# Causal depthwise convolution on TensorE: blocks of 16 phases by 8 channels, or of 32 phases by 4 channels in two column groups

## The chip, the cores and the metric

One Trainium2 chip, all eight NeuronCores, one program. Each core has its own prompt of 2048 tokens and 16 sample tokens; the weights are the same for all. The metric is the device time in microseconds of the slowest core.

## What is computed

One layer of a hybrid decoder (width 1024, bf16 arithmetic, f32 in and out). Both branches read the same normalised input; only what matters here is kept:

```python
h = rmsnorm(x)
a_val, a_gl, a_gate, b_u, b_v, b_gate = split(h @ w_in, 6)        # 1024 columns each
a_in   = a_val * sigmoid(a_gl)                                    # GLU
a_conv = depthwise_conv_valid(concat([buf, a_in]), conv_w) + b    # causal, 31 taps, per channel
a_out  = silu(layernorm(a_conv)) * silu(a_gate)                   # mean and variance over 1024 channels
vn     = layernorm(b_v)
b_out  = b_u * (tril(w_s) @ vn + b_s) * silu(b_gate)              # per head, in chunks of 128 positions
y      = rmsnorm(x + concat([a_out, b_out]) @ w_out)
```

The last 30 rows of `a_in` are an output too. Prompts start from a buffer of zeros.

## The kernel before

The kernel is written engine by engine, each with its own queue in program order and hand-placed semaphores. Accumulators are four PSUM tiles of 128x1024 f32 ("pairs"), handed out in turn (`Pairs.take`): TensorE may write a tile only when the reader named at its previous use has released it. So TensorE runs at most four steps ahead of the engines that read its results.

The stages, in TensorE's order:

- **Start, gates.** x is normalised and transposed to `xT` (features by tokens); `gate` (a helper `feature_major`, L373) makes the gate of branch A into `mixA`.
- **Convolution input**, four rounds `c2` of 256 channels, nine steps `u` each (`conv_in`, L418). A prompt step takes phases 2u and 2u+1 of 16: the stationary operand is `xT[:, k, 2u+j:SEQ:16]`, the 128 tokens of one phase (one of each block of 16 tokens), the moving operand 256 gate columns and 256 value columns, eight contraction steps. Step 8 does the 16 sample tokens, as four column groups of 32 output partitions (L411). ScalarE takes the tanh (L652), VectorE multiplies into `X` (L886).
- **Convolution.** SyncE transposes `X` by DMA into `XT` (L1395): rows are 16 phases by 8 channels, columns are blocks of tokens. For 8 groups of 8 channels, `conv` (L432) does three matmuls a group, one each for the block itself and the two blocks before it, with `T`, a band matrix that VectorE builds from the taps (`conv_matrix`, L900, eight instructions of 128x384). `conv_out` (L918) adds the bias and writes `Y`. There are 16 such steps. Those of round c2 run between the input steps of round c2+1; the last four between value tiles.
- **Value tiles** (`v_tile`, L458, 17 of them, tile 16 the samples as four column groups, L445). VectorE takes mean and variance from PSUM (`v_stats`, L932 to L938), GpSimd the power -1/2 (L1258, L1351), ScalarE writes `vhat` (`v_norm`, L691), which releases the PSUM tile.
- **Statistics of the convolution output** over channels (`conv_stats`, L945): 32 instructions, two for each of 16 phases, each over 512 of the 1024 channels. The 16 for the first half are put after the input steps of round 3, four to a step; the other 16 after value tiles 9 to 16, two to a tile. Then `conv_norm_scale` (L961) aggregates 16 phases.
- **Heads**, eight of five column parts each (`head_in`, L373; `spatial`, L482). VectorE: `head_u` (L984), `spatial` (L996), `head_mix` (L1009). In head 0 the convolution output is normalised in place, 8 phases by VectorE (L973) and 8 by ScalarE (L708), two after each part. Then SyncE transposes `Y` by DMA (L1407), ScalarE applies the silu (`ln_silu`, L719), VectorE multiplies into `mixA` (`mix_a`, L1070), in eight chunks placed in heads 1 to 6 (`CHUNKS`).
- **Output projection** (L528), residual and final norm.

The order around the statistics is written out in VectorE's queue:

```python
for n in range(17):
    v_stats(n)
    if n in (2, 4, 6, 8):
        conv_out(11 + n // 2)
        if n < 6: conv_matrix(13 + n // 2)
    if n >= 9:
        conv_stats(2 * (n - 9), 1)
        conv_stats(2 * (n - 9) + 1, 1)
    if n == 15: sample_v()
conv_norm_scale()
for h in range(8): ...
```

GpSimd loads the taps (`load_taps`, four loads of 786 KB), weight slots, and copies the last rows for the state output (L1284).

Of the kernel before, what the change touches and what calls it, by code (L numbers as in the profile page):

```python
# [6 lines left out]
F32 = mybir.dt.float32  # L7
# [5 lines left out]
D = 1024  # L13
DIN = 6144
CW = 31
# [6 lines left out]
NBK = 128  # L22
NG = 32
LAGS = 48
# [30 lines left out]
CHUNKS = {(1, 3): 0, (2, 2): 1, (3, 0): 2, (3, 3): 3, (4, 2): 4, (5, 0): 5, (5, 3): 6, (6, 2): 7}  # L55
# [14 lines left out]
def x_count(c2, u):  # L70

    return c2 * 17 + min(2 * u + 2, 17)
# [12 lines left out]
def build_program():  # L85
# [14 lines left out]
    wl_d = din("wl", [4, 128, NG * LAGS])  # L100
# [3 lines left out]
    cbB_d = din("cbB", [128, D])  # L104
# [11 lines left out]
    with es:  # L116
# [37 lines left out]
        M8 = new("M8", [128, 8])  # L154
# [4 lines left out]
        slS = new("slS", [128, 8, NS], BF16)  # L159
        yt = new("yt", [128, 2, 8, 128], BF16)  # L160
        smx = new("smx", [128, 51])
        smv = new("smv", [128, 17 * 12 + 17 * 2 + 34])
        sml = new("sml", [128, 16 * 12 + 16 * 2 + 32])
# [6 lines left out]
        XT = at("XT", r2 + 16384, [128, 2, NG, NBK + 16], BF16)  # L170
# [6 lines left out]
        Y = at("Y", r3, [128, 8, PH, 128], BF16)  # L177
        WO = at("WO", r3, [128, 16, D], BF16)

        T = at("T", r5, [128, 2, 8, 8, LAGS], BF16)  # L180
        Wl = at("Wl", r5 + 12288, [128, 2, NG * LAGS], BF16)
        vW2 = at("vW2", r5 + 18432, [128, 2, 8, 256], BF16)
        cbB = at("cbB", r5 + 26720, [128, D], F32)
        slf = at("slf", r5 + 28896, [128, 8, NS], F32)
        yt2 = at("yt2", r5 + 28896, [128, 2, 8, 128], BF16)
# [6 lines left out]
        th = at("th", tb, [128, 2, 2, 256], F32)  # L192
# [3 lines left out]
        rowsf = at("rowsf", tb + 4096, [128, PH, 128], F32)  # L196
# [18 lines left out]
        xss, xms, xr = smx[:, 0:17], smx[:, 17:34], smx[:, 34:51]  # L215
        vbn = smv[:, 0:204].rearrange("p (t k) -> p t k", k=12)
        vmv = smv[:, 204:238].rearrange("p (t k) -> p t k", k=2)
        vr, vnb = smv[:, 238:255], smv[:, 255:272]
        lbn = sml[:, 0:192].rearrange("p (t k) -> p t k", k=12)
        lmv = sml[:, 192:224].rearrange("p (t k) -> p t k", k=2)  # L220
        lr, lnb = sml[:, 224:240], sml[:, 240:256]
# [3 lines left out]
        turned = [[yt[:, j], yt2[:, j]] + [Y[:, c, 8 * j:8 * j + 8, :] for c in range(6)] for j in range(2)]  # L225
# [109 lines left out]
        def _(pe):  # L335
# [86 lines left out]
            def conv(c2, q):  # L422
# [4 lines left out]
                if i == 0:  # L427
                    pe.wait_ge(pool_z, 1)
# [181 lines left out]
        def _(act):  # L610
# [94 lines left out]
            def conv_norm(f):  # L705
                if f == 8:
                    act.wait_ge(dve_ln, 2)
# [882 lines left out]
```

## Time and profile before

| | |
|---|---|
| time, median of 3 runs | 516.42 us (516.29 to 516.76) |
| profiled execution | 516.53 us |
| its span, slowest core (4) | 515.0 us; the eight cores 512.4 to 515.0 |
| granted TensorE clock, core 4 | 0.993 |
| TensorE matmul busy | 500.5 us, 97% |
| VectorE busy | 301.1 us, 58% |
| ScalarE busy | 177.1 us, 34% |
| GpSimd busy | 91.0 us, 18% |
| moved by DMA | 62.39 MB, mean 121 GB/s |

A span runs from the first to the last instruction of the program on that core; the execution's own time is 1.5 us longer. Busy times are unions of instruction times; a matmul's record is longer than its pitch, since matmuls overlap.

### The profile page before, as it was taken

How to read it: one execution, taken by the hardware profiler on the slowest of the kernel's cores; microseconds unless marked ns; L12 is line 12 of the kernel's file. 1: busy time of each engine (PE TensorE's matmuls, PEld its weight loads, DVE VectorE, ACT ScalarE, POOL GpSimd, SP SyncE). 2: the span in 40 equal slices, each digit the busy share in tenths (PEclk: the TensorE clock that was granted, in tenths of full speed). 3: DMA queues.
4: the chain of work that ended last, by engine and by line, in shares of the span. 5: the costliest groups of instructions: out<-in, count | busy, mean ns of one | idle time of the engine just before them, and what ended most of it. 6: DMA issues, size and time to landing. Idle time of an engine off the chain costs nothing.

```text
span 515.0 us, 9221 instructions; the slowest of 8 cores (512.4 to 515.0 us)
## 1 busy us (share of the span) xinstructions
PE 500.5 (97%) x3309; PEld 301.3 (59%) x3339; DVE 301.1 (58%) x646; ACT 177.1 (34%) x257; POOL 91.0 (18%) x121
## 2 busy tenths in 40 slices
PE   6999999999999999999999999999999999999994
PEld 2689567666767776655544566555565444444443
DVE  1555327124585699867589788776765333434534
ACT  2668742111111111144244754548451111111112
POOL 2114311008044071021123200020000000001000
PEclk9899999999999999999999999999999999999998
DMA  7996977907344162350010689969422644334542
GB/s 213 320 321 197 198 194 121 197 9 140 55 84 84 32 110 58 65 102 13 0 53 5 123 94 190 128 98 149 69 35 56 209 137 149 137 123 164 178 154 83
DMA packets 49808, 62.39 MB, mean 121 GB/s; under 512 B 36059, under 2 KB 36491, under 8 KB 49219
## 3 DMA queue, kind: packets, MB, share of 16 engines
q1 hardware_dynamic: 43843, 45.25, 33.3%
q0 software_dynamic: 5632, 16.25, 19.0%
q8 instruction: 27, 0.44, 0.4%
q10 hardware_dynamic: 288, 0.29, 0.2%
q14 instruction: 18, 0.15, 0.1%
HBM read 60.16 MB, written 11.13 MB: 138 GB/s over the span
## 4 chain that ended last, share of the span: by engine, by line
PE 92%; issue 2%; ACT 2%; DMA 2%; DVE 1%; POOL 0%; POOLq 0%; DVEq 0%; SPq 0%; ACTq 0%
PE pp L373 30%; PE pp L418 22%; PE pp L528 20%; PE pp L458 11%; PE pp L432 4%; DMA s_xf<-x 2%; PE pp L357 1%; PE pp L482 1%; PE pp L339 1%; PE pp L540 1%; PE pp L411 0%; PE pp L511 0%; DVE s_xh L850 0%; POOL s_smx L1258 0%; ACT s_xT L626 0%
## 5 line engine op out<-in xcount | busy, mean ns | idle before, releaser
L373 PE MATMUL pp<-s_xT,s_ring 128*128 128x512 bf16 (+2 forms) x1071 | 170.5, 317 | 2.4 <-DVE s_tm L996 1.0
L373 PEld LDWEIGHTS pp<-s_xT,s_ring 128*128 128x128 bf16 x1088 | 105.2, 98 | 61.0 <-issue 2.5
L418 PE MATMUL pp<-s_ring,s_xT 128*128 128x512 bf16 x384 | 85.0, 379 | 0.0
L418 PEld LDWEIGHTS pp<-s_ring,s_xT 128*128 128x128 bf16 x384 | 54.1, 144 | 26.1
L528 PE MATMUL pp<-s_WO,s_mixA 128*128 128x512 bf16 x232 | 56.0, 379 | 0.5 <-issue 0.2
L652 ACT ACTIVATE s_th<-pp 128x512 f32<-128x512 f32 x32 | 19.2, 599 | 108.2 <-PE pp L418 108.2
L528 PE MATMUL pp<-s_WO,s_mixB 128*128 128x512 bf16 x238 | 56.3, 379 | 0.1
L886 DVE SCALAR_TENSOR_TENSOR s_X<-s_th,pp 128x256 bf16<-128x256 f32 x64 | 23.9, 415 | 48.4 <-ACT s_th L652 48.3
L751 ACT ACTIVATE s_yjunk<-s_yb 128x1024 bf16<-128x1024 f32 (+1 forms) x16 | 16.9, 1057 | 89.6 <-DVE s_yb L1082 89.6
L900 DVE TENSOR_SCALAR s_T<-s_Wl,s_M 128x384 bf16<-128x384 bf16 x128 | 41.7, 399 | 0.0
L1284 POOL TENSOR_SCALAR s_rowsf<-s_X 32x2048 f32<-32x2048 bf16 x6 | 32.2, 5373 | 47.7 <-DVE s_aS L881 47.3
L528 PEld LDWEIGHTS pp<-s_WO,s_mixB 128*128 128x128 bf16 x240 | 23.5, 98 | 28.3
L528 PEld LDWEIGHTS pp<-s_WO,s_mixA 128*128 128x128 bf16 x240 | 23.4, 98 | 28.1 <-issue 0.2
L702 ACT ACTIVATE s_sgb<-pp 128x512 f32<-128x512 f32 (+1 forms) x40 | 20.1, 512 | 51.0 <-PE pp L373 47.1
L1082 DVE TENSOR_TENSOR s_yb<-pp,s_yb 128x1024 f32<-128x1024 f32 x15 | 18.3, 1223 | 30.9 <-PE pp L528 30.9
L691 ACT ACTIVATE s_vhat<-pp,s_smv 128x1024 bf16<-128x1024 f32 x16 | 19.2, 1204 | 38.0 <-POOL s_smv L1351 38.0
L458 PE MATMUL pp<-s_ring,s_xT 128*128 128x512 bf16 x128 | 30.2, 379 | 0.0
L458 PE MATMUL pp<-s_vW,s_xT 128*128 128x512 bf16 x128 | 30.2, 379 | 0.0
L1258 POOL TENSOR_TENSOR s_smy<-s_smy,s_mhalf 128x1 f32<-128x1 f32 (+1 forms) x17 | 9.3, 550 | 117.7 <-DVE s_smy L1128 113.0
L984 DVE TENSOR_TENSOR s_ug<-pp,s_sgb 128x512 f32<-128x512 f32 (+1 forms) x40 | 23.2, 580 | 9.7 <-ACT s_sgb L702 9.6
L418 PE MATMUL pp<-s_vW,s_xT 128*128 128x512 bf16 x128 | 27.9, 379 | 0.0
L1009 DVE TENSOR_TENSOR s_mixB<-s_tm,s_ug 128x512 bf16<-128x512 f32 (+2 forms) x40 | 23.4, 585 | 7.3 <-DVE s_ug L984 7.3
(136 smaller groups left out, 515.2 us busy)
## 6 DMA issues: line engine op xcount, KB each, us to landing
s_xf<-x SPq DMA_DIRECT2D x16, 512.0 KB, 16.2
s_ring<-w_in POOLq DMA_DIRECT2D x16, 512.0 KB, 7.5
s_yb<-x SPq DMA_DIRECT2D x16, 512.0 KB, 4.1
y<-s_yb SPq DMA_DIRECT2D x15, 512.0 KB, 3.0
s_wst<-w_in SPq DMA_DIRECT2D x4, 1024.0 KB, 18.1
s_WO<-w_out POOLq DMA_DIRECT2D x8, 512.0 KB, 8.6
s_vW<-w_in POOLq DMA_DIRECT2D x4, 512.0 KB, 9.9
s_st<-st SPq DMA_DIRECT2D x4, 480.0 KB, 13.4
```

The lines of the kernel that those rows point to most:

```text
L373: ins = pe.matmul(out=bk[:, j * 512:j * 512 + n], lhsT=ring[:, s, k, j * 128:(j + 1) * 128], rhs=xT[:, k, col:col + n], start=(k == 0), st ...
L418: ins = pe.matmul(out=bk[:, j * 512:(j + 1) * 512], lhsT=xT[:, k, 2 * u + j:SEQ:PH], rhs=w, start=(k == 0), stop=(k == 7))
L432: ins = pe.matmul(out=bk[:, g * 128:(g + 1) * 128].rearrange("p (c f) -> p c f", f=PH)[:, :, 0:n], lhsT=XT[:, c2 % 2, 8 * q + g, 16 - d:16 ...
L458: ins = pe.matmul(out=bk[0:P, half * 512:(half + 1) * 512], lhsT=xT[:, k, col:col + P], rhs=w, start=(k == 0), stop=(k == 7))
L528: ins = pe.matmul(out=bk[0:P, half * 512:(half + 1) * 512], lhsT=m[:, k % 8, col:col + P], rhs=WO[:, k, half * 512:(half + 1) * 512], star ...
L652: act.activation(out=th[:, n % 2, :, :], in_=bk[:].rearrange("p (a b) -> p a b", a=2)[:, :, 0:256], func=AF.Tanh, scale=0.5).then_inc(act_ ...
L702: act.activation(out=sgb[:, n % 2, 0:cols], in_=pairs.of["b", h, b][:, 0:cols], func=AF.Silu).then_inc(act_gb, 1)
L886: dve.scalar_tensor_tensor(out=X[:, c2 % 2, :, p * 8:(p + 1) * 8], in0=th[:, n % 2, j, :].rearrange("p (g c) -> p g c", c=8), scalar=1.0, ...
L900: ins = dve.tensor_scalar(out=T[:, i % 2, :, c, :], in0=Wl[:, c2 % 2, q * n:(q + 1) * n].rearrange("p (g l) -> p g l", l=LAGS), scalar1=M8 ...
L984: dve.tensor_tensor(out=ug[:, n % 2, 0:cols], in0=pairs.of["b", h, b][:, 512:512 + cols], in1=sgb[:, n % 2, 0:cols], op=ALU.mult).then_inc ...
L1009: ins = dve.tensor_tensor(out=mixB[:, h, col:col + cols], in0=tm[:, i % 2, at0:at0 + cols], in1=ug[:, n % 2, 0:cols], op=ALU.mult)
L1284: pool.tensor_scalar(out=rowsf[96:128, :, :].rearrange("q p (g c) -> q g p c", c=8), in0=X[96:128, c2 % 2, 16 * j:16 * j + 16, :].rearrang ...
```

## The change

Blocks become 32 phases by 4 channels. The stationary operand of an input step is then 64 tokens wide, so two such operands stand side by side in the array: output partitions 0 to 63 for the lower 512 channels, 64 to 127 for the upper 512. A step `u` does four phases, 64 matmuls of 256 columns where there were 16 of 512. With 32 phases, 31 taps reach only one block back, so a convolution group is two matmuls (the block and the one before) in each of the two column groups, where it was three over the whole array. The block before the first of the upper half must be zero; `XZ` is a copy of those columns of `XT`, one to the right, with a zero column, made by ScalarE (`lag_copy`).

Mean and variance now lie on two partitions for a token (lower and upper channels). `conv_stats` is one instruction for each of 32 phases over 512 channels, all 32 after the last convolution step; SyncE swaps the halves of the partitions by DMA (`d_sw`), and `conv_norm_scale` and `conv_norm_shift` run twice, 16 phases each. Normalisation is 32 instructions of 512 elements where it was 16 of 1024; a silu chunk is two instructions of 512. Taps come in 16 loads of 508 KB. The helper forms of `store_rows`, `last_rows`, `mix_a` and the host's layout follow. The core of the diff:

```diff
-CHUNKS = {(1, 3): 0, (2, 2): 1, ...
+CHUNKS = {(2, 0): 0, (2, 2): 1, ...
...
-                for j in range(2):
+                for j in range(4):
                     for k in range(8):
-                        w = ring[:, s:s + 2, k, :] if c2 else vW2[:, :, k, :]
-                        ins = pe.matmul(out=bk[:, j * 512:(j + 1) * 512], lhsT=xT[:, k, 2 * u + j:SEQ:PH], rhs=w,
-                                        start=(k == 0), stop=(k == 7))
+                        for h in range(2):
+                            ins = pe.matmul(out=bk[64 * h:64 * h + 64, j * 256:(j + 1) * 256],
+                                            lhsT=xT[:, k, 4 * u + j:SEQ:QH], rhs=w[:, h, k, :],
+                                            start=(k == 0), stop=(k == 7), skip_group_check=True)
...
+                pe.wait_ge(act_xz, 2 * c2 + q // 2 + 1)
...
                 for g in range(8):
-                    for d in (0, 2, 1):
-                        n = 14 if d == 2 else PH
-                        ins = pe.matmul(out=bk[:, g * 128:(g + 1) * 128].rearrange("p (c f) -> p c f", f=PH)[:, :, 0:n],
-                                        lhsT=XT[:, c2 % 2, 8 * q + g, 16 - d:16 - d + NBK],
-                                        rhs=T[:, i % 2, g, :, 16 * d:16 * d + n], ...
+                    for d in range(2):
+                        n = QH - 2 * d
+                        for h in range(2):
+                            o = bk[64 * h:64 * h + 64, g * 128:(g + 1) * 128].rearrange("p (c f) -> p c f", f=QH)
+                            x0 = 16 + BLK * h - d
+                            xt = XZ[:, 8 * q + g, :] if h and d else XT[:, c2 % 2, 8 * q + g, x0:x0 + BLK]
+                            ins = pe.matmul(out=o[:, :, 0:n], lhsT=xt, rhs=T[:, i % 2, g, h, :, QH * d:QH * d + n], ...
...
+            def lag_copy(c2):
+                if c2:
+                    act.wait_ge(pe_cv, 4 * c2)
+                for j in range(2):
+                    act.wait_ge(d_tr[2 * (c2 % 2) + j], 16 * (c2 // 2 + 1))
...
+                    act.activation(out=XZ[:, 16 * j:16 * j + 16, 1:BLK], in_=XT[:, c2 % 2, 16 * j:16 * j + 16, 80:143],
+                                   func=AF.Copy).then_inc(act_xz, 1)
...
                     tanh(c2, u)
+                    if c2 and u == 1:
+                        lag_copy(c2 - 1)
             for n in range(17):
...
+                if n == 0:
+                    lag_copy(3)
                 v_norm(n)
...
                     if h == 0 and b:
-                        conv_norm(6 + 2 * b)
-                        conv_norm(7 + 2 * b)
+                        for f in range(8 * b - 4, 8 * b):
+                            conv_norm(f)
...
-                for c in range(8):
-                    ins = dve.tensor_scalar(out=T[:, i % 2, :, c, :],
+                for c in range(4):
+                    ins = dve.tensor_scalar(out=T[:, i % 2, :, :, c, :].rearrange("p g h l -> p (g h) l"),
...
-            def conv_stats(f, half):
+            def conv_stats(f):
                 if f == 0:
-                    dve.wait_ge(dve_y, 8 + 8 * half)
-                dve.bn_stats(out=lbn[:, f, 6 * half:6 * half + 6], in_=Y[:, 4 * half:4 * half + 4, f, :]).then_inc(dve_lb, 1)
+                    dve.wait_ge(dve_y, 16)
+                dve.bn_stats(out=lb[:, 0, f, :], in_=Y[:, :, f, :]).then_inc(dve_lb, 1)
...
-                    if c2 == 3 and u < 8:
-                        conv_stats(2 * u, 0)
-                        conv_stats(2 * u + 1, 0)
...
-                if n >= 9:
-                    conv_stats(2 * (n - 9), 1)
-                    conv_stats(2 * (n - 9) + 1, 1)
+                if 9 <= n < 16:
+                    for f in range(max(5 * n - 46, 0), min(5 * n - 41, QH)):
+                        conv_stats(f)
                 if n == 15:
                     sample_v()
-            conv_norm_scale()
+                    conv_norm_scale(0)
+            conv_norm_scale(1)
...
                     if h == 0 and b:
-                        if b == 1:
-                            conv_norm_shift()
-                        for f in range(2 * b - 2, 2 * b):
+                        if b in (1, 3):
+                            conv_norm_shift(b // 2)
+                        for f in range(8 * b - 8, 8 * b - 4):
                             conv_norm(f)
...
+                if c2:
+                    for q in range(4):
+                        load_taps(4 * c2 + q)
                 pool.wait_ge(pe_a, c2 * 9 + 9)
...
+            for a in range(2):
+                sp.wait_ge(dve_lb, 16 * a + 16)
+                f = slice(16 * a, 16 * a + 16)
+                sp.dma_start(out=lb[0:64, 1, f, :], in_=lb[64:128, 0, f, :]).then_inc(d_sw[a], 16)
+                sp.dma_start(out=lb[64:128, 1, f, :], in_=lb[0:64, 0, f, :]).then_inc(d_sw[a], 16)
             sp.wait_ge(pe_v, 17)
```

## Rows read from the trace of the kernel before

**Rows 1.** Page, part 1: busy us (share of span) and instructions of each engine

```profile
PE 500.5 (97%) x3309; PEld 301.3 (59%) x3339; DVE 301.1 (58%) x646; ACT 177.1 (34%) x257; POOL 91.0 (18%) x121
```

**Rows 2.** Busy by stretch: start:end us, length; busy (instructions) of PE, PEld, DVE, ACT, POOL; clock

```profile
145.50:179.00 33.50, 33.50 (x261) 23.76 (x258) 22.35 (x53) 5.02 (x10) 12.43 (x5) 1.00 0.42 76
...
275.80:306.40 30.60, 29.44 (x191) 17.43 (x193) 26.28 (x64) 16.93 (x20) 6.15 (x8) 1.00 0.49 80
```

**Rows 3.** Chain that ended last, two pieces: start us, length us, work

```profile
123.85 1.29 PE pp L432 x24
...
146.95 10.37 PE pp L418 x48
```

**Rows 4.** Timeline of TensorE around the samples' value tile: start us, length us of the merged run

```profile
252.97 0.59 PE L458 MATMUL pp<-s_vW,s_xT 128*128 128x512 bf16 x2
...
253.50 0.28 PE L445 MATMUL pp<-s_ring,s_xT 128*16 128x256 bf16 x2
...
254.26 0.28 PE L445 MATMUL pp<-s_ring,s_xT 128*16 128x256 bf16 x2
...
254.48 0.82 PE L458 MATMUL pp<-s_ring,s_xT 128*128 128x512 bf16 x3
```

**Rows 5.** By line and shape, at 112.7 us, then 113.27 us: xcount | busy us, mean ns

```profile
L418 PE MATMUL pp<-s_vW,s_xT 128*128 128x512 bf16 x1 | 0.4, 379 | 0.0
L411 PE MATMUL pp<-s_vW,s_xT 128*16 128x128 bf16 x4 | 0.2, 223 | 0.0
...
L418 PE MATMUL pp<-s_ring,s_xT 128*128 128x512 bf16 x1 | 0.4, 438 | 0.0
L411 PE MATMUL pp<-s_vW,s_xT 128*16 128x128 bf16 x8 | 0.3, 219 | 0.0
```

**Rows 6.** By line and shape, whole span: xcount | busy us, mean ns | idle before

```profile
L900 DVE TENSOR_SCALAR s_T<-s_Wl,s_M 128x384 bf16<-128x384 bf16 x128 | 41.7, 399 | 0.0
...
L945 DVE BATCH_NORM_STATS2 s_sml<-s_Y 128x6 f32<-128x512 bf16 x32 | 20.4, 678 | 0.0
```

**Rows 7.** Timeline, where the transposed inputs land: [idle before <-what ended it]

```profile
121.81 1.12 POOL L1266 DMA_DIRECT2D s_vW<-w_in  x2 [1.80 <-DMA s_XT<-s_X]
...
124.00 0.60 ACT L652 ACTIVATE s_th<-pp 128x512 f32<-128x512 f32 x1 [2.85 <-PE pp L418]
...
223.42 2.30 ACT L691 ACTIVATE s_vhat<-pp,s_smv 128x1024 bf16<-128x1024 f32 x2 [10.54 <-POOL s_smv L1351]
```

**Rows 8.** Timeline from value tile 9 to head 1: [idle before <-what ended it]

```profile
253.67 1.29 DVE L932 BATCH_NORM_STATS2 s_smv<-pp 128x6 f32<-128x512 f32 x2 [1.66 <-PE pp L458]
...
258.21 1.30 DVE L932 BATCH_NORM_STATS2 s_smv<-pp 128x6 f32<-128x512 f32 x2 [1.40 <-PE pp L458]
...
261.67 1.30 DVE L932 BATCH_NORM_STATS2 s_smv<-pp 128x6 f32<-128x512 f32 x2 [0.33 <-PE pp L458]
...
267.83 1.26 DVE L932 BATCH_NORM_STATS2 s_smv<-pp 128x6 f32<-128x512 f32 x2
...
269.64 1.28 DVE L945 BATCH_NORM_STATS2 s_sml<-s_Y 128x6 f32<-128x512 bf16 x2
...
270.84 1.28 DVE L932 BATCH_NORM_STATS2 s_smv<-pp 128x6 f32<-128x512 f32 x2
...
277.47 1.29 DVE L932 BATCH_NORM_STATS2 s_smv<-pp 128x6 f32<-128x512 f32 x2
...
280.51 1.20 ACT L691 ACTIVATE s_vhat<-pp,s_smv 128x1024 bf16<-128x1024 f32 x1 [2.41 <-POOL s_smv L1351]
...
280.68 1.29 DVE L961 BATCH_NORM_AGGREGATE s_sml<-s_sml 128x2 f32<-128x12 f32 x16
...
282.37 0.69 DVE L984 TENSOR_TENSOR s_ug<-pp,s_sgb 128x512 f32<-128x512 f32 x1
...
286.62 2.37 ACT L708 ACTIVATE s_Y<-s_Y,s_sml 128x1024 bf16<-128x1024 bf16 x2 [2.69 <-DVE s_sml L968]
...
292.13 6.85 PE L373 MATMUL pp<-s_xT,s_ring 128*128 128x512 bf16 x31 [1.00 <-DVE s_tm L996]
```

More of the change, by code:

```diff
@@ L21 @@
 PH = 16
-NBK = 128
 NG = 32
-LAGS = 48
+QH = 32
+BLK = 64
+LAGS = 62
 class Pairs:
@@ L234, in build_program @@
         d_cb = sem("d_cb")
-        d_wl = [sem("d_wl%d" % i) for i in range(2)]
+        d_wl = [sem("d_wl%d" % i) for i in range(4)]
         d_ring = [sem("d_ring%d" % i) for i in range(4)]
@@ L250, in build_program @@
         d_yt = [sem("d_yt%d" % i) for i in range(8)]
+        d_sw = [sem("d_sw%d" % i) for i in range(2)]
         d_st = [sem("d_st%d" % i) for i in range(2)]
@@ L718, in ln_silu @@
                     act.wait_ge(dve_ma, i - 1)
-                act.activation(out=sl[:, i % 2, :].rearrange("p (b f) -> p b f", f=8),
-                               in_=turned[i % 2][c].rearrange("p f b -> p b f"), func=AF.Silu, scale=alg[:, c:c + 1],
-                               bias=alb[:, c:c + 1]).then_inc(act_ln, 1)
+                for h in range(2):
+                    ch = i // 4 + 4 * h
+                    ins = act.activation(out=sl[:, i % 2, 512 * h:512 * h + 512].rearrange("p (b f) -> p b f", f=8),
+                                         in_=turned[i][:, :, 64 * h:64 * h + 64].rearrange("p f b -> p b f"),
+                                         func=AF.Silu,
+                                         scale=alg[:, ch:ch + 1], bias=alb[:, ch:ch + 1])
+                ins.then_inc(act_ln, 1)
             def ln_silu_sample():
@@ L827, in _ @@
                 if h == 0:
-                    conv_norm(14)
-                    conv_norm(15)
+                    for f in range(28, 32):
+                        conv_norm(f)
             for n in range(16):
@@ L1314, in _ @@
                     load_v2(4)
-                    load_taps(0)
-                    load_taps(1)
+                    for i in range(4):
+                        load_taps(i)
             pool.wait_ge(dve_xh, 17)
+            pool.memset(XZ[:, :, 0:1], 0.0)
             pool.memset(XT[:, :, :, 14:16], 0.0).then_inc(pool_z, 1)
@@ L1417, in store_rows @@
                     sp.wait_ge(act_cs, j + 1)
-                sp.dma_start(out=csp_d[0:14, c:c + 128], in_=rowsf[126:127, 2:16, :]).then_inc(d_csp, 16)
-                sp.dma_start(out=csp_d[14:30, c:c + 128], in_=rowsf[127:128, :, :]).then_inc(d_csp, 16)
+                for h in range(2):
+                    sp.dma_start(out=csp_d[:, 512 * h + c:512 * h + c + 64],
+                                 in_=rowsf[64 * h + 63:64 * h + 64, 2:32, :]).then_inc(d_csp, 16)
             def load_state(g):
@@ L1552, in _host_layout @@
         "fgB": rows(inp["final_g"], 128),
-        "cbB": rows(inp["conv_b"], 128),
+        "cbB": np.ascontiguousarray(np.repeat(np.asarray(inp["conv_b"], f).reshape(2, 512), 64, 0)),
         "w30B": rows(cw[30], NS),
```

202 lines of the change are left out of this document (102 added, 100 removed).

## The prediction

> **What bounds the kernel now.** I read the page first, then the stages, then the chain, then the timeline where the order changes. TensorE is busy for 97% of the span [rows 1], so a shorter step on it is worth its length, as long as nobody else sets the pace. The stretches show where that condition is weak. In a round of convolution input VectorE works 22 of 33.5 us, ScalarE 5 and GpSimd 12, so there is room; around head 0 VectorE works 26.3 of 30.6 us [rows 2]. The timeline tells more. From value tile 9 on, VectorE waits 1.66, 1.40 and 0.33 us for TensorE, and after that no more: it goes from one tile to the next without a wait until head 0 begins at 282.37. At 292.13 TensorE waits 1.00 us for VectorE [rows 8]. So at the end of the value tiles VectorE already sets the pace, hidden by TensorE's four PSUM tiles of lead, and at head 1 that lead is used up.
>
> **TensorE, per step.** A convolution step is now 24 matmuls in 1.29 us [rows 3] for 16x128 + 8x112 = 2944 columns, 0.44 ns each. After: 16 rounds of two matmuls side by side, 8 of 128 and 8 of 120 columns. If a round takes the time of one matmul, that is 1984 columns, 0.87 us; the gain is 0.42 us a step, 6.7 us over 16.
>
> That rounds do run side by side is shown by the sample tiles: four column groups of 256 columns start their first and eighth rounds 253.50 and 254.26 [rows 4], so a round is 0.76/7 = 0.109 us, not four times that. An input step is now 16 x 10.37/48 = 3.46 us [rows 3]; after, 32 rounds of 0.109, 3.49 us. 32 steps cost about 1.0 us more.
>
> Going into column groups and back is not free. The last full matmul before the sample tile starts at 253.18 (a record of 0.38 us [rows 5], ending at 253.56), has streamed its columns by 253.40, and the first group starts at 253.50; the last round is through at 254.37 and the next full matmul starts at 254.48 [rows 4]. That is 0.21 us for both ways. The four convolution steps between value tiles pay it, and half of one more where the values begin: 0.95 us. Input and convolution steps of rounds 1 to 3 follow each other in the same form. TensorE's own sum is -6.7 + 1.0 + 0.95 = **-4.75 us**, all of it before value tile 9 ends.
>
> **Weight loads** double in columns, since each 64-token operand is loaded for half the output channels. A load of 16 columns held its first matmul by 223 - 219 = 4 ns, a strided load of 128 by 438 - 379 = 59 ns [rows 5]. A strided load of 64 should lie between 4 and 59 ns, near half, 30 ns; two in a row are 8 to 118 ns against rounds of 109 and 54. I take it as hidden and keep the upper end for a rival.
>
> **VectorE, statistics.** Here the change costs. The 32 instructions are the same size as before, but 16 of them leave input round 3, where there was room, and all 32 now stand after value tiles 9 to 15: 4, then five times 5, then 3. Two take from 269.64 to 270.84 [rows 8], 0.60 us each in line (0.68 as a record of its own [rows 6]). A tile's own statistics take 267.83 to 269.64, 1.8 us; with five, 1.8 + 3.0 = 4.8 us a tile, against 3.46 us of TensorE. Up to the start of the last tile's statistics (277.47), VectorE has 18 more: 10.8 us. The first half of the aggregation moves there too: 280.68 to 282.37, 1.69 us. The waits of 1.40 and 0.33 us are used up; the one of 1.66 before tile 9 stays, since tile 9 must come first. Together 10.8 + 1.69 - 1.73 = **+10.8 us**. The second half of the aggregation takes the place of the one that stood there. So head 0 begins on VectorE at about 293.2 instead of 282.4, measured from value tile 9.
>
> What waits for it: a PSUM tile comes free when ScalarE has made vhat, 4.2 us after VectorE begins with that tile (277.47 to 281.71 for the last one [rows 8]). The last value tile needs the PSUM tile of value tile 11, whose statistics begin at 253.67 + 4.2 + 3 x 4.8 = 272.3; so it can start at 276.5. TensorE would be ready five tiles after the samples' one, at 254.48 + 5 x 3.46 = 271.8. It stands there for 4.7 us, and the steps behind wait in turn for the next two tiles. Head 1's first step waits for head 0's second spatial result in both kernels, now with no lead left to lose, so the 10.8 us arrive there in full. After that TensorE has no wait in the trace of before that could be shortened to win it back.
>
> **Head 0 itself.** After the shift ScalarE does four normalisations of 512 where it did two of 1024 in 2.37 us [rows 8]. An activation of 512 took 0.60 us [rows 7], so 2.4 us: nothing. If length didn't count it would be 4 x 1.2, 2.4 us more; that end goes to the range. VectorE's four instead of two lie beside this wait.
>
> **What I cost at nothing.** One VectorE instruction of 512 for the two of 256 in an input step, read across phases: equal work; if it ran at half the speed, and a full one takes about what ScalarE takes for 512, 0.60 us [rows 7], 8 of them would add some 5 us a round. The band matrix, 4 instructions of 992 for 8 of 384 (0.40 us each as a record [rows 6]): 29% more elements, between none and 2 us a step. Both lie within the 11 us a round that VectorE is free [rows 2]; with both at their worst, 5 + 4 x 2, the cover ends, and 2 us a round would show. `lag_copy`: two copies of 1008, about 1.2 us each, in ScalarE's queue ahead of the third tanh. The transposed inputs have landed by 121.81, the tanh is due at 124.00 [rows 7], so the second copy ends about a microsecond ahead of it; a later landing delays tanh, and TensorE has four PSUM tiles before it notices. In front of the first vhat the copies wait for the same landings that stand in GpSimd's queue ahead of that vhat's power; ScalarE waited for GpSimd there until 223.42 [rows 7], so at worst one copy, 1.2 us, is added, against a lead of three value tiles. GpSimd's last rows go from 32 partitions to 128 at the same 2048 elements each; if partitions run side by side it costs the same, and even doubled, GpSimd's 12 us a round stay under 33 [rows 2]; four times as long would hold up SyncE's next transposes. The tap loads wait in GpSimd's queue for matrices that VectorE builds by input step 4, ahead of a wait for step 8, so they hold nothing. SyncE's four swaps stand in front of the output transposes, which need the normalisation anyway, and land under the last tile's statistics.
>
> **The sum.** 516.5 (the profiled execution, 0.1 above the median of the runs) - 4.75 + 10.8 = **522.5 us**.
>
> **Rivals.**
>
> *TensorE's saving comes through.* If VectorE's delay at head 0 is under 4.75 us, the kernel gets faster, down to 516.5 - 4.75 = 511.8 where it is hidden altogether. It decides at the cost of one statistics instruction in line: 18 s + 1.69 - 1.73 < 4.75 means s below 0.27 us. For it: TensorE's lead hides VectorE today. Against it: 0.60 us is measured at the same place and size, and the wait of 1.00 us shows the lead spent [rows 8]. 8%.
>
> *Weight loads bound the rounds.* If two loads queue one behind the other at 59 ns, a round is 118 ns: 1024 input rounds lose 9 ns each, 9 us, and 256 convolution rounds 64 ns each, 16 us. Halfway and full, that is 535 to 548 us. The 16-column loads speak against it: 4 ns, and four of them fit under a round without lengthening it. 8%. The Trainium skill speaks against this change here: "TensorEngine Tiling (Array Packing)", Restrictions, has column tiling switch off the fast weight load, and "TensorE: Matmul & The Clock Gate", LDWEIGHTS, gives a load as its columns over 1.2 in ns. By that, an estimate, 64 columns are 53 ns, two 107, and the convolution rounds alone cost 13.6 us, 536 us in all; by that rule 16 columns should have held their matmul for 13 ns, and the trace shows 4 [rows 5].
>
> *The groups don't overlap.* At 64 columns wide each matmul then pays for itself: 64 x 0.109 = 6.98 us an input step, 113 us more in all, 7 from the convolution where 6.7 were gained; about 650 us. The sample rows overlap four groups [rows 4]. 2%.
>
> **Numbers.** 82% for the forecast, 8, 8 and 2 for the rivals. From the bounds, the forecast's own time can lie from 519 (loads and switches cheaper, statistics 0.5) to 527 (ScalarE's 2.4 us and some VectorE lag in the rounds); to hold 8 in 10 I give 518 to 529. About 0.2%, 1.0 us, is what a measurement of this kernel can tell from no change. Faster 0.08; the same 0.03, from the forecast's low tail; slower 0.89.
>
> **What would show it.** Right: convolution steps of about 0.87 us; input steps of 3.5; VectorE without idle time from value tile 9 or 10 to head 0; TensorE standing first before the last value tile, for about 5 us, and some 10 us in all up to head 1; the output projection as long as now. Wrong: TensorE without waits there; input steps well over 3.5 us, or weight loads that end the waits; a wait for `XZ`.

## The result and the profile after

The changed kernel takes 555.41 us (median; 554.15 to 557.26) where the kernel before took 516.29 beside it: ratio 1.076 [1.0743, 1.0777], 39 us slower. The forecast was 522.5, range 518 to 529: right in direction, short by 33 us. In some executions the cores of one die run at a lower clock whatever the kernel; the ratios leave those out, and for two runs below too few others are left, so they are read core by core.

The page's part 1 of the kernel after, on its slowest core (core 2, span 553.9 us; answers to [rows 1]), with the granted clock in 40 slices of the span:

```profile
PE 510.7 (92%) x4973; PEld 342.2 (62%) x5003; DVE 318.8 (58%) x576; ACT 194.6 (35%) x289; POOL 113.1 (20%) x135
...
PEclk9999999799999999996997999999999999999998
```

TensorE has fallen from 97% to 92% of a longer span, and the clock shows three dents. Where they lie is told by TensorE's waits (line and what ended the wait: us in total, times, longest):

```profile
PE pp L468 <- DVE s_Y L942: 12.2, 1, 12.2
PE pp L468 <- ACT s_vhat L712: 5.6, 2, 4.7
PE pp L423 <- issue: 4.3, 1, 4.3
PE pp L377 <- DVE s_tm L1020: 2.2, 2, 1.2
...
PE pp L377 <- ACT s_vhat L712: 1.5, 1, 1.5
PE pp L492 <- DVE s_ug L1008: 1.5, 1, 1.5
PE pp L377 <- DVE s_ug L1008: 1.4, 1, 1.4
```

(`issue` means that the profile shows no other engine to have ended the wait.) Before, TensorE waited 1.0 us for another engine after its first input step, in one piece [rows 8]. Now, besides pieces under 1 us, there is one of 12.2 for a convolution output, one of 4.3 in the input steps that no other engine ended, one of 4.7 ahead of the last value tile (the predicted one), and five that sum to 6.6 in heads 0 and 1. The chain gives the steps themselves, the answers to [rows 3]:

```profile
100.72 4.27 issue
...
139.96 0.87 PE pp L443 x32
...
166.56 7.41 PE pp L423 x128
```

A convolution step takes 0.87 us, as forecast. An input step (64 matmuls) takes 7.41/2 = 3.71 us, not 3.49. The stretches show the clock behind each hold (start:end, length; busy of PE, PEld, DVE, ACT, POOL; clock is the third number from the end):

```profile
105.00:131.00 26.00, 26.00 (x436) 25.77 (x438) 6.77 (x7) 5.64 (x9) 8.49 (x3) 0.90 0.23 43
...
256.00:262.00 6.00, 6.00 (x20) 2.32 (x19) 5.58 (x15) 2.10 (x2) 1.47 (x4) 0.65 0.01 1
...
297.00:310.00 13.00, 8.89 (x31) 3.53 (x32) 12.27 (x31) 3.61 (x3) 2.22 (x6) 0.74 0.00 1
```

A mean of 0.90, 0.65 or 0.74 is a mix of the two levels, 2.4 and 1.2 GHz. Ahead of each fall TensorE had stood 4.3, 12.2 and 4.7 us. Where TensorE is busy throughout, the price can be read off: 26 x 0.10 = 2.6 us in the first stretch, 6 x 0.35 = 2.1 in the third.

The starts of the stages say how the 39 us divide. First the kernel after, then the kernel before, on the profiled core of each (first and last start of a line's matmuls: value tiles, head 0's first spatial product, output projection):

```profile
L468 PE MATMUL pp<-s_ring,s_xT x128: 377/380/635, 222.1 to 303.7; 128*128 128x512 bf16 x128
...
L492 PE MATMUL pp<-s_wsT,s_vhat x128: 216/219/220, 310.1 to 427.7; 128*128 128x128 bf16 x128
...
L538 PE MATMUL pp<-s_WO,s_mixA x232: 378/380/380, 434.8 to 538.4; 128*128 128x512 bf16 x116
```

```profile
L458 PE MATMUL pp<-s_ring,s_xT x128: 377/379/391, 213.7 to 273.7; 128*128 128x512 bf16 x128
...
L482 PE MATMUL pp<-s_wsT,s_vhat x128: 219/219/219, 279.1 to 388.7; 128*128 128x128 bf16 x128
...
L528 PE MATMUL pp<-s_WO,s_mixA x232: 379/379/379, 395.8 to 499.4; 128*128 128x512 bf16 x116
```

Up to the first value tile: 222.1 - 213.7 = +8.4; from the first input step on it is +9.7 (138.5 against 128.8), since that step starts 1.3 us earlier here (83.6 against 84.9). Value tiles: 88.0 - 65.4 = +22.6. Heads: 124.7 - 116.7 = +8.0. Output projection to the end: 119.1 against 119.2.

The 12.2 us have a chain of their own, in the timeline of the kernel after:

```profile
225.03 0.28 DVE L1222 TENSOR_SCALAR s_aS<-s_aS 128x256 f32<-128x256 f32 x1
...
235.29 3.71 ACT L681 ACTIVATE s_rowsf<-s_X 128x2048 f32<-128x2048 bf16 x1
...
243.89 3.64 ACT L681 ACTIVATE s_rowsf<-s_X 128x2048 f32<-128x2048 bf16 x1 [3.92 <-DMA csp<-s_rowsf]
249.34 2.67 SPq L1505 DMA_DIRECT2D s_aS<-s_aS  x4
...
253.35 1.23 DVE L942 TENSOR_TENSOR s_Y<-pp,s_cbB 128x1024 bf16<-128x1024 f32 x1 [18.69 <-DMA s_aS<-s_aS]
...
254.72 3.57 PE L468 MATMUL pp<-s_ring,s_xT 128*128 128x512 bf16 x8 [12.22 <-DVE s_Y L942]
```

And in the kernel before, the issue of the same copies and `conv_out` 14:

```profile
235.33 2.62 SPq L1478 DMA_DIRECT2D s_aS<-s_aS  x4
...
242.66 1.23 DVE L918 TENSOR_TENSOR s_Y<-pp,s_cbB 128x1024 bf16<-128x1024 f32 x1
```

The diff moves the wait for the sample rows' copies from `conv_out` 14 to `conv_out` 12: the buffer `aS4` keeps its place, but the part of `Y` that shares it is now written from 12 on. Before, the copies were issued 7.3 us ahead of `conv_out` 14, which had no wait for them. Now the rows are ready at 225.03; but their four copies stand in SyncE's queue behind `store_rows(3, ...)`, which wait for ScalarE's two `last_rows` and for the store between them. So they are issued at 249.34, VectorE stands 18.69 us, and its PSUM tiles with it.

### The profile page after: what moved, and what is told of

Same layout as the page of the kernel before. It is cut to its first block, busy times and chain, and to the rows that moved or that the text cites. A ratio compares the mean times of both kernels' runs of the same rounds, so it can differ in the third digit from the quotient of the medians.

```text
span 553.9 us, 12592 instructions; the slowest of 8 cores (544.5 to 553.9 us)
## 1 busy us (share of the span) xinstructions
PE 510.7 (92%) x4973; PEld 342.2 (62%) x5003; DVE 318.8 (58%) x576; ACT 194.6 (35%) x289; POOL 113.1 (20%) x135
## 4 chain that ended last, share of the span: by engine, by line
PE 74%; DVE 8%; issue 5%; DMA 5%; ACT 5%; SPq 2%; POOL 0%; DVEq 0%; POOLq 0%; ACTq 0%
PE pp L377 23%; PE pp L423 22%; PE pp L538 19%; PE pp L468 4%; DMA s_wst<-w_in 3%; DVE s_lb L969 3%; PE pp L443 2%; DVE s_smv L956 2%; ACT s_rowsf L681 1%; ACT s_Y L729 1%; PE pp L361 1%; PE pp L492 1%; ACT s_sl L742 1%; DMA s_XT<-s_X 1%; DMA csp<-s_rowsf 1%
## 5 line engine op out<-in xcount | busy, mean ns | idle before, releaser
L423 PE MATMUL pp<-s_ring,s_xT 128*64 128x256 bf16 x1536 | 90.6, 279 | 0.0
L423 PEld LDWEIGHTS pp<-s_ring,s_xT 128*64 128x64 bf16 x1536 | 88.9, 198 | 0.1
L913 DVE SCALAR_TENSOR_TENSOR s_X<-s_th,pp 128x512 bf16<-128x512 f32 x32 | 35.1, 1104 | 51.6 <-ACT s_th L662 51.6
L1307 POOL TENSOR_SCALAR s_rowsf<-s_X 128x2048 f32<-128x2048 bf16 x6 | 44.1, 7348 | 66.6 <-DVE s_aS L910 54.7
L468 PE MATMUL pp<-s_ring,s_xT 128*128 128x512 bf16 x128 | 33.6, 411 | 17.8 <-DVE s_Y L942 12.2
L925 DVE TENSOR_SCALAR s_T<-s_Wl,s_smx 128x992 bf16<-128x992 bf16 x64 | 45.1, 767 | 0.0
L423 PE MATMUL pp<-s_vW,s_xT 128*64 128x256 bf16 x512 | 32.2, 291 | 4.3 <-issue 4.3
L423 PEld LDWEIGHTS pp<-s_vW,s_xT 128*64 128x64 bf16 x512 | 31.7, 198 | 4.8 <-issue 4.7
L468 PEld LDWEIGHTS pp<-s_ring,s_xT 128*128 128x128 bf16 x128 | 12.7, 103 | 34.0 <-issue 21.8
L468 PE MATMUL pp<-s_vW,s_xT 128*128 128x512 bf16 x128 | 31.5, 391 | 0.0
```

The source lines that it names most:

```text
L423: ins = pe.matmul(out=bk[64 * h:64 * h + 64, j * 256:(j + 1) * 256], lhsT=xT[:, k, 4 * u + j:SEQ:QH], rhs=w[:, h, k, :], start=(k == 0), s ...
L468: ins = pe.matmul(out=bk[0:P, half * 512:(half + 1) * 512], lhsT=xT[:, k, col:col + P], rhs=w, start=(k == 0), stop=(k == 7))
L913: dve.scalar_tensor_tensor(out=X[:, c2 % 2, :, :].rearrange("p g (c f) -> p (g c) f", f=QH)[:, :, 4 * u:4 * u + 4], in0=th[:, n % 2, :, :] ...
L925: ins = dve.tensor_scalar(out=T[:, i % 2, :, :, c, :].rearrange("p g h l -> p (g h) l"), in0=Wl[:, q, :].rearrange("p (g l) -> p g l", l=L ...
L1307: pool.tensor_scalar(out=rowsf[:].rearrange("q p x -> q x p"), in0=X[:, c2 % 2, 16 * j:16 * j + 16, :].rearrange("q g (c p) -> q (g c) p", ...
```

## The experiments

Each edit is made in the changed kernel. My theory: the excess over the forecast is four things that add up (sample rows, a late instruction fetch, strided weight loads, low clock behind the holds), on top of the predicted statistics.

**1. Sample rows first.**

```diff
+            sp.wait_ge(dve_as, 1)
+            for j in range(4):
+                sp.dma_start(out=aS[:]...[:, j // 2, :, j % 2, :], in_=aS4[...]...).then_inc(d_as, 16)
             store_rows(3, 0)
             store_rows(3, 1)
-            sp.wait_ge(dve_as, 1)
-            for j in range(4):
-                sp.dma_start(out=aS[:]...)
             sp.wait_ge(d_as, 64)
```

> The changed kernel (555.4 us) with one thing moved: SyncE issues the four copies of the sample rows right behind the last transpose of X, ahead of the last rows of the fourth channel block. Theory (the wait for these copies, moved by the change from conv_out 14 to conv_out 12, holds TensorE 12.2 us and its clock then stands at the lower level for some 10 us): the 12.2 us and about 5 us of low clock go, 536 to 540 us, ratio to the kernel before 1.038 to 1.046. Rival 1 (the hold only moves to ScalarE, whose strided last rows of 3.65 us each then stand ahead of vhat of tile 3): 3 to 6 us of hold stay, 541 to 546 us. Rival 2 (VectorE would have been late anyway, since its statistics bound this stretch): under 5 us gained, 551 to 555 us.

Measured: 542.39 us, ratio 1.0526 [1.0507, 1.0545]: 13 us less. The theory's 536 to 540 is missed; rival 1's figure holds, and its reason: the wait for `s_Y` is gone, and ScalarE's queue (core 4) holds the next one.

```profile
234.26 3.76 ACT L681 ACTIVATE s_rowsf<-s_X 128x2048 f32<-128x2048 bf16 x1
237.81 1.17 ACT L712 ACTIVATE s_vhat<-pp,s_smv 128x1024 bf16<-128x1024 f32 x1
242.77 3.75 ACT L681 ACTIVATE s_rowsf<-s_X 128x2048 f32<-128x2048 bf16 x1 [3.79 <-DMA csp<-s_rowsf]
246.32 3.36 ACT L712 ACTIVATE s_vhat<-pp,s_smv 128x1024 bf16<-128x1024 f32 x3
```

The normalisation that should follow 237.81 waits until 246.32, and TensorE stands 2.6 us for it (7.4 us in two waits on `vhat`, the other one 4.8).

**2. The state copy elsewhere.** Two runs: behind the output transposes, and half-way through the gates.

```diff
-            sp.wait_ge(pe_a, 2)
+            sp.wait_ge(pe_g, 14)
             sp.dma_start(out=css3[:, 0:29, :], in_=st3[:, 1:30, :]).then_inc(d_shift, 16)
```

> The changed kernel with the 1.9 MB copy of the state rows from DRAM to DRAM moved behind the transposes of the normalised convolution, so that it no longer runs during the first input steps. Theory (TensorE's instructions are late there because their fetch stands behind this copy, on cores 0, 1, 2, 5 and 6): the 4.3 us gap at 100 us and the 6.8 us of low clock behind it go, 546 to 549 us, and the first block of input steps takes about 29.8 us as the others do. Rival 1 (the change's four times more instructions are too many for the fetch, whatever else runs): the gap stays in the same step, 553 to 556 us. Rival 2 (the copy meets the fetch at its new place too): the gap is gone at 100 us and one of 3 us or more stands behind 330 us.

> The changed kernel with the state copy issued half-way through the gates (after gate step 14 of 28), where a step of TensorE issues few and long instructions, instead of at the first input steps. Theory (the fetch of TensorE's instructions stands behind this copy when it needs 128 instructions in 15 us): no gap over 1 us in the first block of input steps on any core, the block's clock at the upper level throughout, 546 to 549 us. Rival 1 (the gap is the fetch's own): 553 to 556 us. Rival 2 (the copy now holds the weight loads of GpSimd or the x tiles): the gap at 100 us is gone, but TensorE waits over 2 us among the gates, 549 to 553 us.

No ratio for either. In `shift_early` two executions took 548.07 us (the profiled one, its cores 543.5 to 546.5) and 550.39; in `shift_late` the six cores whose clock did not fall took 543.0 to 546.5. Neither has a gap over 1 us in the input steps on any core. Over all runs here, TensorE stood over 2 us in the first block of input steps on 23 of 56 cores where the copy stayed at its place (the changed kernel and six experiments), and on none of 48 where it was moved (the longest there was 1.4, in `three_moves` below). The traffic of DMA queues from 86 to 101 us (packets, MB, share of 16 engines) points to the mechanism, first on core 2 of the changed kernel, which has the gap, then the instruction queue alone on its core 4, which has none:

```profile
q1 hardware_dynamic: 32, 1.90, 57.5%
q0 software_dynamic: 284, 1.03, 41.1%
q8 instruction: 1, 0.02, 0.6%
...
css<-st SPq DMA_DIRECT2D x1, 1856.0 KB, 13.4
```

```profile
q8 instruction: 3, 0.05, 1.6%
```

The copy fills more than half of the engines for 13.4 us. On core 2 one packet of instructions came through in that time, on core 4 three, and three also on core 2 of `shift_early`. All 56 cores follow this: the 16 with one packet stood 4.0 to 5.3 us, the 20 with two between nothing and 3.4, and none of the 20 with three stood at all. In the kernel before, each of the eight cores also got one packet of this queue beside the same copy and none stood; its steps have a quarter of the matmuls. (The 128 instructions in 15 us of the second expectation are too few: on core 2, 308 matmuls and 308 loads ran between 83.0 and 100.4.) So the copy's place is shown to be a cause; that TensorE stood for want of instructions is read from these counts, and what decides which cores are caught was not settled. The gap and the low clock behind it cost 5 to 7 us (555.4 less 550.4 or 548.1; in the trace 4.3 + 2.6 = 6.9). The same steps, undisturbed, stay at full clock:

```profile
83.00:123.00 40.00, 40.00 (x732) 39.48 (x726) 15.01 (x23) 7.87 (x14) 8.96 (x4) 1.00 0.48 81
```

**3. The weight loads' step.** The input steps' operand, 64 tokens, read with other steps.

```diff
-                                            lhsT=xT[:, k, 4 * u + j:SEQ:QH], rhs=w[:, h, k, :],
+                                            lhsT=xT[:, k, 64 * (4 * u + j):64 * (4 * u + j) + 64], ...
```

> The changed kernel with each input step's weight load reading 64 neighbouring tokens instead of every 32nd (so the convolution reads the wrong tokens; same columns, same count). Theory (two column groups' loads of a strided operand take 198 ns against 109 ns and set the round at 116 ns): the round falls to 109 ns, an input step from 3.73 to about 3.50 us, 32 steps give 7 us, 547 to 549 us. Rival (the round of two groups is bounded by issue or by how the groups overlap, not by the load): the step stays at 3.7 us, 554 to 556 us.

> The changed kernel with each input step's weight load reading 64 tokens 16 apart (32 bytes) instead of 32 apart (64 bytes); the convolution then reads only part of the tokens, some of them twice. Theory (the price of a strided load goes with the distance, as 59 ns were exposed for 128 columns at 32 bytes in the kernel before while two loads of 64 at 64 bytes set a round of 116 ns): the load takes under 150 ns and the step 3.50 us as with neighbouring tokens, 548 to 550 us. Rival (any distance costs the same): load 198 ns and step 3.73 us as at 64 bytes, 554 to 556 us.

> The changed kernel with each input step's weight load reading 64 tokens 31 apart (62 bytes) instead of 32 apart (64 bytes; 16 apart, 32 bytes, was dearer still at 213 ns against 196); the convolution reads other tokens. Theory 1 (only steps that are powers of two are dear): the load takes 110 ns and the step 3.50 us as with neighbouring tokens, 547 to 550 us. Theory 2 (any step over a neighbour costs, about as the row at 64 bytes): load 190 to 215 ns, step 3.70 to 4.0 us, 553 to 562 us.

Measured: 549.30 us for neighbours (1.0659 [1.0642, 1.0676]), 561.05 for 16 apart (1.0882 [1.086, 1.0904]), 555.11 for 31 apart (1.0762 [1.074, 1.0784]). The load records, in this order, with 32 apart first (ns shortest/median/longest):

```profile
L423 PEld LDWEIGHTS pp<-s_ring,s_xT x1536: 184/196/223, 120.6 to 220.0; 128*64 128x64 bf16 x192
```

```profile
L423 PEld LDWEIGHTS pp<-s_ring,s_xT x1536: 106/110/111, 120.5 to 216.3; 128*64 128x64 bf16 x192
```

```profile
L423 PEld LDWEIGHTS pp<-s_ring,s_xT x1536: 194/213/223, 121.2 to 226.6; 128*64 128x64 bf16 x192
```

```profile
L423 PEld LDWEIGHTS pp<-s_ring,s_xT x1536: 186/198/216, 121.1 to 220.8; 128*64 128x64 bf16 x192
```

And two input steps from each chain: neighbours, 16 apart, 31 apart.

```profile
164.25 6.99 PE pp L423 x128
```

```profile
169.81 7.89 PE pp L423 x128
```

```profile
166.89 7.36 PE pp L423 x128
```

So 3.50, 3.95 and 3.68 us a step, against 3.71 at 32 apart. With neighbours the matmul bounds the round, as forecast; with any of the three steps the load does. Both theories of distance fall: 32 bytes are dearer than 62 or 64, and 31 tokens (198 ns) are no cheaper a load than 32 (196). A record is not the price of a load, since records overlap: at 32 apart two loads go into a round of 116 ns. In the total the strided loads are worth 6.1 us. On cores without the gap, the stretch from the first input step to the first value tile takes 125.5 to 126.8 us with neighbours (cores 4 to 6) and 131.1 and 131.5 in the changed kernel (cores 4 and 3); the kernel before had 128.8.

**4. Statistics over half the channels.**

```diff
-                dve.bn_stats(out=lb[:, 0, f, :], in_=Y[:, :, f, :]).then_inc(dve_lb, 1)
+                dve.bn_stats(out=lb[:, 0, f, :], in_=Y[:, 2:4, f, :]).then_inc(dve_lb, 1)
```

> The changed kernel with each of the 32 statistics of the convolution over half of its channels (256 elements instead of 512; the normalisation is then over half the channels). Theory (VectorE's statistics of some 0.6 us times five a tile hold the value tiles 9 to 16): VectorE's tile falls from 4.8 to about 3.4 us, the 4.74 us hold ahead of the last value tile and the low clock behind it go, 545 to 548 us. Rival 1 (by the sum on record the aggregations and the exchange of statistics keep head 0 waiting as long): 551 to 554 us. Rival 2 (the hold is hidden behind the earlier one for the sample rows): no change, 555 us.

Measured: 546.12 us, 1.0598 [1.0577, 1.0619], 9.3 us less. Two rows of core 1, the statistic and TensorE's longest wait on `vhat`, now 1.1 instead of 4.7:

```profile
L969 DVE BATCH_NORM_STATS2 s_lb<-s_Y x32: 397/408/428, 268.4 to 290.9; 128x6 f32<-128x256 bf16 x32
```

```profile
PE pp L468 <- ACT s_vhat L712: 2.1, 3, 1.1
```

The heads, though, stay at 123.6 us (293.1 to 416.7 on this core): the length of the statistics explains the hold among the value tiles and only 1 of the 8 us among the heads.

**5. ScalarE's last rows in another order of access**, on top of as_first: the two rearranged operands swap which of them is stepped.

> As as_first, and ScalarE's last rows of the fourth block are written in the order of memory and read with a step instead of read in order and written with a step of 256 bytes (the two stored rows then hold their channels in the wrong places of the buffer, same bytes). Theory (the hold of 2.5 to 4.3 us that as_first leaves among value tiles 2 to 4 is ScalarE's two last rows of 3.65 us each ahead of the normalisation): an instruction falls to about 1.9 us and the hold to under 1 us, 538 to 540 us against 542.4. Rival (the write with a step is not what doubles it, 128 partitions are): it stays at 3.6 us, 541 to 543 us.

Measured: 544.12 us, 1.0558 [1.0532, 1.0585]; no gain, as the rival has it, and 1.7 us above `as_first`. (Each element still goes to its own place; the remark on wrong places was mistaken.) The second row is of the kernel before, over 32 partitions; the third, of the changed kernel, has sixteen instructions over 128 partitions and one over 16 (first three numbers: shortest, median, longest):

```profile
L681 ACT ACTIVATE s_rowsf<-s_X x2: 3706/3709/3712, 235.2 to 243.9; 128x2048 f32<-128x2048 bf16 x2
```

```profile
L660 ACT ACTIVATE s_rowsf<-s_X x2: 1907/1907/1907, 225.7 to 231.9; 32x2048 f32<-32x2048 bf16 x2
```

```profile
L626 ACT ACTIVATE s_junk<-s_xf x17: 1038/1057/1094, 7.1 to 56.3; 128x1024 bf16<-128x1024 f32 x16, 16x1024 bf16<-16x1024 f32 x1
```

The same 2048 elements a partition take 1.91 us in the kernel before and 3.71 in the changed one, whichever side is stepped. But the rival's reason, the 128 partitions, does not fit the traces: 1024 elements in order take the same time on 16 partitions as on 128, some 1.05 us, so 2048 would take about 2.1. What changed as well is the access: before, both sides moved at least eight neighbouring elements at a time, now one side goes single element by single element, in `rows_contig` too. That this step is what doubles the time is likely, but no run changes it alone.

**6. Does it add up?** Orders changed, arithmetic kept. `three_moves`: as_first, the early state copy, and conv steps behind value tiles 1 to 4 with three statistics a tile from tile 5. `five_moves` adds the first aggregation (with its power and shift) at tiles 13 to 15, and ScalarE's second last rows one tile later. `five_own` gives `aS4` a buffer of its own, without the wait. `five_contig` is `five_moves` with neighbouring tokens.

```diff
-                if n == 15:
-                    sample_v()
-                    conv_norm_scale(0)
+                if n == 13:
+                    conv_norm_scale(0)
+                if n == 15:
+                    sample_v()
+                    conv_norm_shift(0)
...
-                if n == 1 or n == 2:
-                    last_rows(n - 1)
+                if n == 1 or n == 3:
+                    last_rows(n // 2)
```

> The changed kernel with three orders changed and all of its arithmetic kept: the four copies of the sample rows ahead of the last rows of the fourth block (as in as_first), the state copy issued half-way through the gates instead of at the first input steps, and the last four conv steps behind value tiles 1 to 4 instead of 2, 4, 6 and 8, so that VectorE takes three statistics a tile from tile 5 on instead of five from tile 9. Theory (the excess over the prediction is made of separate holds that add up): 555.4 less 13 for the sample rows (measured), 8 for the fetch and 9 for the statistics (stats_half measured 9.3) is 525, range 522 to 529, ratio 1.013 to 1.027. Rival 1 (the holds hide one another, the last one stays): 530 to 540. Rival 2 (the earlier conv steps wait for the transposes or the band matrices): TensorE stands over 3 us behind value tile 1 or 2, 527 to 533.

> As three_moves, with two more orders changed, arithmetic kept: the first aggregation of the statistics and its power on GpSimd at value tile 13 and its shift at tile 15 instead of ahead of and behind the last tile; ScalarE's second last rows after the normalisation of tile 3 instead of tile 2. Theory (what three_moves has left of the excess is, among the heads, 7.3 us against the kernel before, 124.0 us from the first spatial matmul to the output projection against 116.7, because the last tile's statistics and head 0's shift stand behind the first aggregation; and 2 to 3 us among the value tiles at the last rows): heads 119 to 121 us, value tiles 66 to 68 us, 524 to 528 us in all against 532.8. Rival (the heads' 7 us is ScalarE's and GpSimd's: 4 normalisations of 0.73 us a part instead of 2 of 1.19, two powers of 2.93 us instead of one): heads stay at 123 us or more, 529 to 531 us.

> As five_moves, with the sample rows in a buffer of their own (1 KB), so that conv_out 12 needs no wait for their copies at all. Theory (core 1 of five_moves, 530.6 us where the other seven take 521 to 524, is late because its four copies landed after 7.4 us and conv_out 12 waited for them): no core is over 526 us, 522 to 527 us, ratio 1.013 to 1.022. Rival (something else of that core holds it): one or more cores stay at 529 us or above, 529 to 532 us.

> As five_moves, with the weight loads of the input steps over neighbouring tokens (the convolution reads the wrong tokens, same columns and count). Theory (every hold found is independent, and the strided loads are worth the 5.3 us that contig_tokens shows from the first input step to the first value tile): five_moves less 5 to 6 us, 518 to 523 us, so within 1.5% of the kernel before. Rival (TensorE's saving is then swallowed by VectorE, which takes 1.1 us for the input product and 1.6 us for a band matrix in the same steps): less than 2 us below five_moves.

| run | us | ratio | spans of the profiled cores |
|---|---|---|---|
| three_moves | 532.75 | 1.0333 [1.0316, 1.0349] | 526.7 to 531.6 |
| five_moves | 530.97 | 1.0294 [1.0267, 1.0322] | 521.3 to 524.3, core 1 530.6 |
| five_own | 526.68 | 1.0227 [1.0193, 1.026] | 521.0 to 524.9 |
| five_contig | 526.39 | 1.0181 [1.0125, 1.0237] | 515.3 to 519.6 |

`three_moves` lies at rival 1's 530 to 540, above the 525 of my theory: its three moves give 22.7 us where the figures found one by one promised 30, so these do not simply add. What was left were the heads (124.0) and waits on `vhat` among the value tiles. `five_moves` takes the heads to 119.1 us (284.9 to 404.0, core 2; 119.1 to 119.5 on all), as the theory had it. Its rival, heads at 123 or more, falls, though the first of GpSimd's two powers moved along with the aggregation:

```profile
L492 PE MATMUL pp<-s_wsT,s_vhat x128: 216/219/219, 284.9 to 396.9; 128*128 128x128 bf16 x128
...
L538 PE MATMUL pp<-s_WO,s_mixA x240: 379/379/390, 404.0 to 507.6; 128*128 128x512 bf16 x120
```

But its time missed the 524 to 528 and lies in the rival's 529 to 531 for another reason: in the profiled execution core 1 waited once more for the sample rows, the last of whose copies landed only 7.4 us after its issue there:

```profile
230.82 1.23 DVE L942 TENSOR_TENSOR s_Y<-pp,s_cbB 128x1024 bf16<-128x1024 f32 x1 [6.00 <-DMA s_aS<-s_aS]
```

In `five_own` no core of the profile is above 525, but in another of its executions one core took 528.1, over the 526 expected, so this wait is not all that can make one core late. `five_contig` took 521.2 and 521.3 us in two executions, 526.4 and 527.0 in two, half of them above the 518 to 523 expected. By the ratios it is 0.0113 x 515.6 = 5.8 us below `five_moves`; by the middle of the profiled cores 523.1 - 518.1 = 5.0. That is near the 5 to 6 expected, though the interval is wide. With neighbouring tokens and the holds gone, the cores are some 5 us above those of the kernel before (median 518.1 against 513.3). None of these is faster than the kernel before.

## Why the prediction was wrong

**Right.** Convolution steps of 0.87 us side by side in two column groups. VectorE's 4.8 us a tile: the statistics of the last tiles start 4.8 us apart, and TensorE stood, by that mechanism, ahead of the last value tile, 4.74 us for the 4.7 worked out:

```profile
296.05 1.27 DVE L956 BATCH_NORM_STATS2 s_smv<-pp 128x6 f32<-128x512 f32 x2
...
300.84 1.28 DVE L956 BATCH_NORM_STATS2 s_smv<-pp 128x6 f32<-128x512 f32 x2
...
300.71 3.57 PE L468 MATMUL pp<-s_ring,s_xT 128*128 128x512 bf16 x8 [4.74 <-ACT s_vhat L712]
```

The output projection is as long as before. The rival that the groups don't overlap is out, and so is the one that TensorE's saving comes through.

**The step that failed first: a wait that the diff moves was not costed.** The prediction went through statistics, loads, matrices, copies and swaps, but not through `if i == 14` becoming `if i == 12` in `conv_out`. It should have asked what stands ahead of those copies on SyncE, and on whom that waits: 12.2 us, plus the low clock behind. Taking the hold away gave 13 us, and 2.6 us of it came back as a wait for ScalarE. ScalarE's last rows, from 32 to 128 partitions, were not in the list either; only GpSimd's were. They took 3.71 us for 1.91, and stand in that very chain.

**"I take it as hidden" for the weight loads: half wrong.** The convolution's loads, over neighbouring columns, are hidden: 16 rounds in 0.87 us are 54 ns a round with two loads in each. The input steps' are not: a round is 7.41/64 = 0.116 us, close to the 118 kept as the upper end, and the step misses by 0.22 us, 32 times 7 us; 6.1 measured. So the rival of bounded rounds came true where the operand is strided, near its price for the input steps (9 us) and with none of its 16 for the convolution. By the Trainium skill's "TensorE: Matmul & The Clock Gate", LDWEIGHTS, a load takes its columns over 1.2 in ns; by that, an estimate, a load of 64 columns is 53 ns, and two in turn, at 107, would bound the convolution's rounds. The 54 ns there speak against two in turn, though not against 53 for one.

**Instructions were counted as work, not as something to be fetched.** TensorE's program grows from 3309 records to 4973, most in the input steps. The 4.3 us gap with its low clock, 5 to 7 us, needs both the denser program and the state copy that runs just then: the kernel before has the same copy at the same steps and no gap on any core. No step of the prediction looked at it.

**The low clock behind a hold was no term of the sum.** Behind each of the three long holds here (4.3, 12.2 and 4.7 us) the clock stood at the lower level for a while; where it can be read off, that cost 2.6 and 2.1 us.

**VectorE's +10.8 in the heads: right in size, partly for another reason.** TensorE's waits for it come to 4.7 + 6.6 = 11.3 us. But with half statistics the heads kept 7 of their 8 us; moving the first aggregation, its power and its shift ahead of the last tiles, and the last rows, took 5. That first aggregation was in the sum (1.69) as mere length; the run suggests that what hurt was its place, ahead of the last tile's statistics, though it does not part it from the other things moved. The 2.4 us that stay (119.1 against 116.7) are near ScalarE's four normalisations of 512 in 2.93 us for two of 1024 in 2.37 [rows 8], 4 x 0.56 = 2.2 us in line, costed at nothing in the sum and left to the range; that this is the cause is argued, not shown.

TensorE's own term holds at best once the loads are out: with neighbouring tokens, the stretch from the first input step to the first value tile takes 125.0 us on core 7 of `five_contig`, which has no wait there, 3.8 less than the 128.8 before, for -5.0 + 1.0 + 0.1 = -3.9 worked out for that part. The other cores of that run took up to 126.7. Together, and roughly, since the parts do not simply add: 39 us are the forecast's 6, about 13 from the sample rows, 5 to 7 from the fetch and 6 from the strided loads. The 7 or so that are left were not divided further; the low clock behind the last value tiles (13 x 0.26 = 3.4 us at most) and ScalarE's normalisations (2.2) lie in them.

## What to carry over

Read a diff for the indices of its waits before its arithmetic: a buffer that shares its place with another takes over that one's due times, and a wait that was free two convolution steps later stood behind a whole queue here. Splitting a matmul into column groups doubles its loads and its instructions: here that was cheap for contiguous operands, not for strided ones, and the denser program was sensitive to a large copy that ran beside it. When the bound engine is to stand for as long as here (4.3 us and more), ask for the low clock behind the wait too. And gains found one by one need not add up.

## What the runs showed of the hardware

- With two column groups, the record of a strided weight load of 64 columns is 196 ns at a step of 64 bytes, 198 at 62 and 213 at 32, where neighbours have 110: the smallest of the three steps is the dearest. What a round of two loads and two matmuls took was 116, 115 and 123 ns, against 109. In the kernel before, full-width loads of 128 columns at 32 bytes had records of 144 ns, and an input step, at 3.46 us, was as short as a value tile, whose loads are over neighbours.
- Instruction packets can come late beside a DRAM-to-DRAM copy of 1.9 MB: with one packet in 15 us TensorE stood 4.0 to 5.3 us (16 cores of the changed kernel and its variants), with three not at all (20 cores).
- ScalarE took 1.06 us for 1024 elements in order on 128 partitions and 1.04 on 16. Its copies of 2048 elements took 1.91 us in runs of eight (32 partitions) and 3.71 with one side stepped by single elements (128 partitions).
- VectorE's input product, read across phases, took 1104 ns for 512 elements, where two of 256 had taken 415 each. That is near the worst end that the prediction gave it, and hidden as it said.
